# A barrier between the recurrent part and attention opened for three engines, and the first row maxima moved ahead of the last normalisation

## The diff under test

TensorE and ScalarE still drain and count at the border, but they no longer wait for the others. TensorE waits instead until each bank has been read for all its recurrent jobs. VectorE no longer waits at a barrier either. It waits for the three mask selections of GpSimd, walks through the first four events of attention (the row maxima of four pairs of heads), and only then does the last normalisation, drains and counts. GpSimd and SyncE wait for the count of four as before.

```diff
-        pool_const = sem("pool_const")
+        pool_const, masks_in = sem("pool_const"), sem("masks_in")
...
             for m in (mask_s[:, S - P:S], mask_w[:, 512:640]):
                 nc.gpsimd.affine_select(out=m, in_=m, compare_op=ALU.is_ge, fill=NEG, base=0,
-                                        pattern=[[-1, P]], channel_multiplier=1)
+                                        pattern=[[-1, P]], channel_multiplier=1).then_inc(masks_in, 1)
             nc.gpsimd.affine_select(out=mask_w[:, 0:P], in_=mask_w[:, 0:P], compare_op=ALU.is_gt, fill=NEG, base=0,
-                                    pattern=[[1, P]], channel_multiplier=-1)
+                                    pattern=[[1, P]], channel_multiplier=-1).then_inc(masks_in, 1)
             end_stage(pool, "C")
...
-            end_stage(act, "C")
+            act.drain().then_inc(stage_end["C"], 1)
...
-            end_stage(pe, "C")
+            pe.drain().then_inc(stage_end["C"], 1)
+            last_c = JOB[("int", NT - 1, 1)]
+            for b in range(8):
+                pe.wait_ge(bank_read[b], sum(j % 8 == b for j in range(last_c + 1)))
...
-            normalise(NT - 1)
-            end_stage(dve, "C")
-
-            for e in EVENTS:
+            dve.wait_ge(masks_in, 3)
+            for n_event, e in enumerate(EVENTS):
+                if n_event == 4:
+                    normalise(NT - 1)
+                    dve.drain().then_inc(stage_end["C"], 1)
                 if e[0] == "scores":
                     _, t, kind, h = e
```

## The program it belongs to

```python
# recurrent half, per chunk; ends with the head normalisation and a gate
h = num / jnp.maximum(jnp.abs(den), jnp.exp(-m_t))[..., None]
...
h = rms_norm(h, head_norm_w.reshape(M_HEADS, M_HEAD_DIM)).reshape(B, S, M_WIDTH)
return (jax.nn.sigmoid(o_pre.astype(jnp.float32)) * h).astype(q_pre.dtype)
...
# attention half, per branch (compressed, selected, window)
s = jnp.where(mask, s.astype(jnp.float32), -jnp.inf)
m = jnp.max(s, axis=-1, keepdims=True)
...
p = jnp.exp(s - m)
return p / jnp.maximum(jnp.sum(p, axis=-1, keepdims=True), 1e-30)
...
# the block
y = jnp.concatenate([y_m, y_n], axis=-1) @ w_out[l]
x = x + g_m * rms_norm(y, norm_mix_post[l])
h = rms_norm(x, norm_ffn_pre[l]) * (1.0 + sc_f) + sh_f
y = hier_moe(h, router_grp_w[l], router_grp_b[l], router_exp_w[l], router_exp_b[l], expert_w1[l], expert_w3[l], expert_w2[l])
x = x + g_f * rms_norm(y, norm_ffn_post[l])
```

## The kernel as it stood

| | before |
|---|---|
| time, middle of three runs | 1506.67 us |
| time of the profiled execution | 1513.64 us |
| its span | 1511.8 us |
| TensorE (PE) busy | 1336.7 us, 88% |
| VectorE (DVE) busy | 596.0 us, 39% |
| ScalarE (ACT) busy | 396.7 us, 26% |
| mean granted TensorE clock | 0.952 |

### Its profile

The page is one execution under the profiler, slowest core; times in us unless marked ns, Lnnn a source line. Parts: engine busy times, 40 slices in busy tenths (PEclk is TensorE's granted clock), DMA queues, the critical chain, the costliest instruction groups (busy, mean ns, idle before and its releaser), DMA issues.

```text
span 1511.8 us, 17010 instructions
## 1 busy us (share of the span) xinstructions
PE 1336.7 (88%) x6325; PEld 674.7 (45%) x6325; DVE 596.0 (39%) x1331; ACT 396.7 (26%) x878; POOL 81.8 (5%) x113
## 2 busy tenths in 40 slices
PE   4899999999997898998899973999999999989930
PEld 3644444464664444444455541454344444434410
DVE  3526446510334666666522246232222322322206
ACT  4244211113665565555422220000000000000005
POOL 0000000010002100000000000000000000000014
PEclk9999999999997999999999985999999999999985
DMA  9813145330004691000092262999999999999959
GB/s 337 171 42 103 65 167 179 99 112 0 1 1 112 127 331 64 1 1 1 13 377 98 98 257 98 349 389 394 410 395 403 399 410 399 396 414 386 415 211 297
DMA packets 111537, 322.05 MB, mean 213 GB/s; under 512 B 28877, under 2 KB 53593, under 8 KB 103129
## 3 DMA queue, kind: packets, MB, share of 16 engines
q1 hardware_dynamic: 98376, 290.96, 52.2%
q0 software_dynamic: 6288, 18.90, 3.9%
q10 hardware_dynamic: 6784, 11.02, 2.0%
HBM read 280.44 MB, written 43.03 MB: 214 GB/s over the span
## 4 chain that ended last, share of the span: by engine, by line
PE 38%; DMA 8%; SPq 5%; DVE 4%; issue 2%; ACT 2%; POOL 1%; PEldq 1%; PEld 0%; DVEq 0%; ACTq 0%; POOLq 0%
PE ps L1492 7%; PE ps L1547 7%; DMA arena<-expert_w 7%; PE ps L1536 7%; PE ps L1586 6%; SPq L675 4%; PE ps L1396 2%; PE ps L1413 2%; PE ps L1433 2%; PE ps L1526 1%; ACT arena L1064 1%; POOL arena L866 1%; PE ps L1467 1%; PEldq L1628 1%; DMA arena<-d_y,arena 1%
## 5 line engine op out<-in xcount | busy, mean ns | idle before, releaser
L1249 PE MATMUL ps<-arena 128*128 128x512 f32 x512 | 222.0, 593 | 0.0
L1547 PE MATMUL ps<-arena 128*32 128x256 f32 (+1 forms) x1408 | 190.0, 485 | 14.0 <-DMA arena<-expert_w 12.2
L1586 PE MATMUL ps<-arena 128*32 128x256 f32 (+2 forms) x832 | 152.7, 498 | 3.5 <-issue 2.2
L1249 PEld LDWEIGHTS ps<-arena 128*128 128x128 f32 x512 | 96.6, 190 | 117.8 <-issue 117.7
L1260 PE MATMUL ps<-arena 128*128 128x512 f32 (+1 forms) x384 | 146.1, 539 | 1.4 <-DVE arena L1682 1.4
L1547 PEld LDWEIGHTS ps<-arena 128*32 128x32 f32 (+1 forms) x1408 | 71.8, 123 | 117.9 <-issue 100.8
L1536 PE MATMUL ps<-arena 128*128 128x512 f32 x256 | 113.9, 602 | 2.8 <-DVE arena L2107 2.8
L1492 PE MATMUL ps<-arena 128*128 128x512 f32 x256 | 113.7, 596 | 0.0
L1064 ACT ACTIVATE arena<-arena 128x640 f32<-128x640 f32 (+7 forms) x128 | 92.7, 725 | 59.5 <-DVE arena L1895 59.5
L1260 PEld LDWEIGHTS ps<-arena 128*128 128x128 f32 x384 | 73.5, 194 | 67.1 <-issue 58.2
L1413 PE MATMUL ps<-arena 128*128 128x128 f32 x528 | 80.2, 285 | 21.4 <-ACT arena L1064 9.2
(11 more groups left out here) (339 smaller groups left out, 1269.4 us busy)
## 6 DMA issues: line engine op xcount, KB each, us to landing
arena<-expert_w SPq DMA_DIRECT2D x96, 2048.0 KB, 34.1
arena<-ada_w SPq DMA_DIRECT2D x12, 2048.0 KB, 9.2
d_y<-arena SPq DMA_DIRECT2D x25, 512.0 KB, 6.7
arena<-x SPq DMA_DIRECT2D x16, 512.0 KB, 5.4
arena<-w_in SPq DMA_DIRECT2D x4, 2048.0 KB, 10.7
d_y<-arena ACTq DMA_DIRECT2D x40, 128.0 KB, 8.0
arena<-w_out SPq DMA_DIRECT2D x2, 2048.0 KB, 13.8
out<-arena SPq DMA_DIRECT2D x8, 512.0 KB, 2.7
```

The lines of the kernel that those rows point to most:

```text
L1249: last = nc.tensor.matmul(b, w(k), hT[:, k, 512 * c:512 * c + 512], start=(k == 0), stop=(k == KT - 1))
L1547: last = nc.tensor.matmul(ps[width * j:width * j + width, 2 if width == 64 else 3, 0:span], xgT[s][:, k, lo:lo + width], w_up[slots[n]][:, ...
L1586: last = nc.tensor.matmul(dst, hid_T[s][:, at_:at_ + width], w_down[slot][:, k, span * j:span * j + span], start=(k == 0), stop=(k == 3))
```

## Expected

The prediction saw no throughput bound at the border, only one chain of small steps crossing it. From 1506.67 us it took 3.0 for the border and 1 for the clock, giving 1503 us, between 1498 and 1508.

## On the chip

The kernel needs nearly the same time, 0.31% less.

The changed kernel took 1504.38 us in the middle of 15 runs (1500.94 to 1509.76), the kernel before 1512.81 us in the middle of 15 runs beside it (1503.97 to 1514.13). The ratio is 0.9969 with a 95% interval of 0.9955 to 0.9984, so the gain is about 4.7 us and between 2.4 and 6.8. The middles of the two sets lie further apart, 8.4 us, the means (1511.2 and 1505.2 us) 6.0; why they do is part of what follows.

The account below looks back on a forecast made before the run.

Parts of the forecast that it names:

- the row maxima leave the path: At the border into attention: first scores start at about 467.1 us, so VectorE, idle then, finishes the maxima by about 470.
- the root and a table load of 1.28 us stay on it: At the border, on ScalarE: root still ends at 471.0 us, the exponentials' table load of 1.28 us follows at once.
- the first exponential starts 3.0 us earlier: At the start of attention: first exponential at about 472.35 us instead of 475.33, 3.0 us off the total.
- forecast as 1.3 and about 3: TensorE at the border: with scores in the gap it idles 1.3 us and later about 3 us, instead of 6.89 us.
- The end of the stage: At the border: stays at 472.7 us, hanging on root and last normalisation; it releases the stores and weight loads.
- a clock that holds: TensorE in early attention: perhaps half of the 6.8 us lost to the low clock comes back; about equal chances.
- one that falls a little later: TensorE in early attention: the clock still falls, a little later, and nothing comes back; about equal chances.
- a sum that started from 1506.67 us: Whole kernel: 1506.67 us less 3.0 at the border and 1 for the clock, about 1503 us.
- The danger that was named: Behind attention: work 3 us earlier against transfers, TensorE meets another gap and 20 us low-clock stretch; up to 10 us lost, about 1513.

## Review

### Why the prediction was right on the border and left out the end of the kernel

**The main cause is the border: the first exponential comes 3.0 us sooner, and that gain lasts.** The prediction said that the row maxima leave the path, that the root and a table load of 1.28 us stay on it, and that the first exponential starts 3.0 us earlier. Measured from VectorE's last read of a bank, the first exponential stood at 8.34 to 8.35 us in five profiles with the old border (three of the kernel before, two of it with waits added that were met already) and at 5.37 to 5.38 us in four with the new one (two of the changed kernel, two with TensorE's waits changed): 2.97 us. At the last copy of expert results, almost 1000 us later, the gain was still there: it came 987.25 to 990.42 us behind the same mark with the old border and 983.20 to 985.83 us with the new one, 3.8 us between the means. TensorE's single wait of 6.89 us became one of 1.60 and one of 3.39 us, forecast as 1.3 and about 3. The end of the stage stayed 5.68 us behind the last bank read, as forecast.

**What the two halves of the change are worth.** With the barrier open and the old order on VectorE the first exponential stood 6.19 us behind the last bank read. So 2.15 us come from the open barrier and 0.82 us from the maxima ahead of the normalisation. Of the 2.15 us, 1.33 are ScalarE's table load: behind the closed barrier it ran after the first row maximum, with the barrier open it ran at once behind the root.

**The clock was low for a shorter time, and what that is worth was not measured alone.** The prediction gave equal chances to a clock that holds (about half of 6.8 us back, at most 3.5) and to one that falls a little later (nothing), and took 1 us on average; equal chances of 3.4 us and of nothing make 1.7, so the 1 is an error of the sum. Neither happened as it was told. The clock fell in every profile, 1.7 to 3.1 us behind the last bank read with the old border and 1.9 to 4.2 us with the new one. It was then at 1.2 GHz for 20.5 us in all five profiles with the old border, for 17.1 us in three with the new one and for 10.2 us, in two pieces, in the fourth. The Trainium skill ("TensorE: Matmul & The Clock Gate", What's actually happening) says that the low clock is the default and activity releases it; the traces agree in that the clock fell in a gap of TensorE or soon behind one, and came back only in stretches where TensorE had been working (in the kernel before at 490.1 us, with TensorE at work again since 483.7). Attention from its first exponential on took 272.35, 275.40, 272.83, 272.08 and 272.70 us with the old border (middle 272.70, mean 273.07) and 272.69, 272.03, 271.86 and 271.53 us with the new one (middle 271.95, mean 272.03). So this term is 0.7 to 1.0 us, near the 1 that was forecast, but no larger than its scatter; that it came out near is luck, as it followed from neither way. Twelve filler matmuls made the clock high for nearly all of the stretch; attention then took 274.13 us, but the fillers had delayed the first transposes by about 4 us themselves.

**The step that failed: a sum that started from 1506.67 us and had no term behind attention.** It was 1506.67 - 3.0 - 1 = 1503, 3.7 us less. The kernel before took 1512.81 us in the middle of 15 runs, not 1506.67 (and 1510.66 and 1511.77 us in the middle of 35 and 23 later ones), and the middles moved by 8.4 us, more than double the forecast. What the sum put at nothing is a stretch behind the experts. There TensorE steps through the branches of a loop whose bodies are all skipped. In five of eleven profiles TensorE came last there: its sequencer stood still twice on the way, in the kernel before for 3.88 and 7.55 us, and the first gather of results came 12.0 to 13.7 us behind the last copy of results; in the other six it came 7.2 to 8.1 us behind it, released by ScalarE. That is 5.4 us between the means (13.10 and 7.66). In every one of the five, 5 packets of code were moved in this stretch (55 in the whole execution), in every one of the six 3 (53). That TensorE stood waiting for code is inferred from this; the profile does not say for which engine a packet was, and why two more are moved in some executions stays open. The kernel before, unedited, had the long tail in two of three profiles and the changed one in one of two. A term of 5 us that comes and goes was larger than the whole effect, and three times of the kernel before could not show where its middle lay. When times gather in two groups, a middle can jump from one to the other, which would account for the rest: the means of the two sets differ by 6.0 us where the middles differ by 8.4.

**Was the tail a gain of the change?** The theory that it was, by a shift of TensorE's code, fell, since both kernels, unedited, showed both tails. The runs with seven waits added that were met already had not settled it: in the kernel before, right behind the closed barrier, they went with a short tail and 1507.91 us (1510.66 us for the kernel before beside it), and ahead of the loop with a long tail and 1512.05 us (1511.77 us). Compared at like tails, the change is worth about the same in either. With the long tail the mean span was 1512.1 us for three profiles with the old border and 1508.1 us for two with the new one. With the short tail it was 1504.6 and 1500.6 us, two each. Both differences are about 4 us, which is the 3.0 of the border and about 1 behind it, though spans within one such group lie up to 4.6 us apart. The measured ratio of 0.9969 (4.7 us, 2.4 to 6.8) covers it. It stays open whether the change also alters how often the tail is short. Ten of 15 times of the kernel before were 1510.99 us or more, and ten of 15 of the changed one 1504.91 us or less, which would fit such a shift, but nine profiles are too few to say so, and nearly all of those times have no profile.

**The danger that was named did not come.** The prediction feared one more gap with a stretch of low clock behind attention, up to 1513 us. From 745 to 1445 us the mean granted clock was 0.95 or 0.96 in all five profiles with the old border and 0.96 in all four with the new one.

### What to carry to other kernels

When a barrier stands where one slow chain (here square, table load, root) is the last to arrive, ask which engines wait for it without needing it; the gain is the work they can do in its shadow, and no more than what stood behind the barrier on the new path, here 3 us out of an idle gap of 6.9 us. Look also at what an engine does between passing the barrier and its first use of data, such as a table load: with the barrier open it can slide ahead of the data. And before crediting or forecasting a few microseconds in a long kernel, profile each version more than once and cut the span into stretches from fixed marks, so that a scatter of 5 us elsewhere is not booked to the change.

### What the runs showed of the hardware that was not expected

- Skipped code costs time, and not the same each time. Behind the experts 5 or 3 packets of the instruction queue q8 were moved, 0.08 or 0.05 MB, which is about 16 KB each; the Trainium skill ("Advanced Engine Details and Errata", ISA Cache) gives a cache line of 16 KB, and the packets agree. The sequencer's two stops were 3.88 and 7.55 us in one profile, 3.75 and 6.20 us in another, 3.65 and 7.34 us in a third.
- Once low, the clock stayed so for 20.5 us in the kernel before, though TensorE was busy for 13.51 of the 17 us from 473 to 490. With the first scores in the gap it came back after 6.8 us in one profile and fell again 3.4 us later.
- A float32 matmul of 512 columns stands as two records in the trace (7 as x14, 5 as x10); a filler sized by the record is twice as long as meant.
